# A sixth block of modulation rows on TensorE, a ring of four from the V product on, and a tenth pair of buffers

## The diff under test

The last of the six blocks (the second half of the scale of the second norm) leaves VectorE and becomes eight "scale" steps of 1 MB on TensorE beside the KV product, two for each chunk of w_in; the 16 gate steps are spread over KV and Q1, two for each chunk, where twelve stood in KV and four in Q1. ScalarE copies the sums, TensorE turns them into columns in eight small matmuls, and VectorE adds the bias. From the V product on the ring has four slots, and the pair of the other two is loaded with weights of the first job; a new buffer, `extra`, is a tenth pair, and it is issued ahead of the first chunk of Q1. Four tables of slot numbers are loaded after the last summed row, into the room of silu_c. VectorE's sums in the output product are 15, 12, 5 and 0 rows in place of 15, 15, 12 and 6. The small matmuls for the table of jobs stand inside the first job's gate product.

```diff
+DVE_HALVES = 5
...
-        (KV_, 1): [("qT", 0)], (Q1_, 0): [("convsum",)], (Q1_, 1): [("kT",)], (Q1_, 2): [("convsq",)], (V_, 2): [("qT", 1)],
+        (KV_, 1): [("qT", 0)], (Q1_, 0): [("scale_cols",)], (Q1_, 1): [("kT",), ("convsum",)], (Q1_, 2): [("convsq",)], (V_, 2): [("qT", 1)],
...
             if g == KV_:
-                seq += [("gate", 3 * c + i) for i in range(3)]
-            elif g == Q1_ and c < 2:
-                seq += [("gate", 12 + 2 * c + i) for i in range(2)]
+                seq += [("gate", 2 * c), ("gate", 2 * c + 1), ("scale", 2 * c), ("scale", 2 * c + 1)]
+            elif g == Q1_:
+                seq += [("gate", 8 + 2 * c), ("gate", 9 + 2 * c)]
...
-             (2, 2): [("half", 4)], (3, 1): [("half", 5)], (3, 2): [("shift",), ("logits", 0), ("logits", 1), ("logits", 2)]}
+             (2, 2): [("half", 4)], (3, 2): [("shift",), ("logits", 0), ("logits", 1), ("logits", 2)]}
...
+NARROW, NARROW_SLOTS = NUMBER["win", V_, 0], 4
+PLACE = [(n - NPRE) % (PRE_SLOTS if n < NARROW else NARROW_SLOTS) for n in range(NPRE)]
+EARLIER = [max((m for m in range(n) if PLACE[m] == PLACE[n]), default=n - PRE_SLOTS) for n in range(NPRE)]
...
+        extra = sb("extra", [P, 2 * CH])
...
-        job_pairs += [nT_all[:, 0:2 * CH], big[:, TT * D:2 * TT * D], once[:]]
+        job_pairs += [nT_all[:, 0:2 * CH], big[:, TT * D:2 * TT * D], once[:], extra[:]]
-        first_pairs = (0, 1, 8, 2, 3, 6, 7, 4, 5, 0, 1, 2)
-        next_pairs = (3, 4, 5, 0, 1, 2, 3, 4, 5, 0, 1, 2)
+        first_pairs = (9, 0, 1, 8, 2, 3, 6, 7, 4, 5, 0, 1)
+        next_pairs = (2, 3, 4, 5, 0, 1, 2, 3, 4, 5, 0, 1)
...
             for n, (kind, *at) in enumerate(CHUNK_STEPS):
-                sp.wait_ge(slot_free, n + 1)
+                if n == NARROW + NARROW_SLOTS:
+                    sp.wait_ge(slot_free, used_chunk(NARROW - 1))
+                    sp.dma_start(job_pairs[3], weights[5 // 4][FIRST_EXPERT, 5 % 4]).then_inc(job_landed[3], 16)
+                if n == NUMBER["win", Q1_, 0]:
+                    sp.dma_start(job_pairs[first_pairs[0]], weights[0][FIRST_EXPERT, 0]) \
+                        .then_inc(job_landed[first_pairs[0]], 16)
+                sp.wait_ge(slot_free, used_chunk(EARLIER[n]))
...
-            for i in (5, 2, 0, 1, 3, 4, 6, 7, 8, 9, 10, 11):
+            for i in (6, 3, 1, 2, 4, 7, 8, 9, 10, 11):
...
                 elif s == 8:
-                    sp.wait_ge(half_free, 8)
+                    sp.wait_ge(half_free, 2 + DVE_HALVES)
                     sp.wait_ge(gatedT_done, 1)
-                    sp.wait_ge(half_step, HALF_SLOTS + 6 * KT)
+                    sp.wait_ge(half_step, HALF_SLOTS + DVE_HALVES * KT)
...
+                elif kind == "scale":
+                    c = step[1]
+                    if c == 0:
+                        pe.wait_ge(modcol_saved, 8)
+                    for i in range(2):
+                        for h in range(2):
+                            at = 64 * h + 32 * i
+                            mm = pe.matmul(T[at:at + 32, :], silu_c[:, 2 * c + i, :],
+                                           slot(n)[:, (2 * i + h) * N:(2 * i + h + 1) * N],
+                                           start=(c == 0), stop=(c == KT // 2 - 1))
+                    mm.then_inc(slot_free, 1)
+                elif kind == "scale_cols":
+                    pe.wait_ge(scale_row, 1)
+                    for q in range(8):
+                        mm = pe.matmul(T[:, q:q + 1], modrow[:, 0, q % 4 * P:(q % 4 + 1) * P],
+                                       k_("pick")[:, q // 4:q // 4 + 1], start=True, stop=True)
+                    mm.then_inc(scale_col, 1)
...
-                    if m == 1 and first:
-                        table()
-                    elif m == 1:
+                    if m == 1 and not first:
...
+                        if first and m == 0 and i == 4:
+                            table()
...
             copy(vtok[:, 2:4], ps[:, 2:4, SEQ:N]).then_inc(v_saved, 1)
+            act.wait_ge(slot_free, used_chunk(NUMBER["scale", KT // 2 - 1]))
+            copy(modrow[:, 0, :], T).then_inc(scale_row, 1)
...
             finish_heads(N)
 
+            dve.wait_ge(scale_col, 1)
+            tt(modcol[:, 4, 8:16, 0], T[:, 0:8], par("b_scale"), ALU.add).then_inc(scale_added, 1)
...
             for g in range(4):
-                sum_rows((15, 15, 12, 6)[g])
+                sum_rows((15, 12, 5, 0)[g])
...
-    nc = bacc.Bacc("TRN2", target_bir_lowering=False, num_devices=1)
+    nc = bacc.Bacc("TRN2", target_bir_lowering=False, num_devices=1, dynamic_dma_scratch_size=4096)
```

More of the change, by code:

```diff
@@ L116 @@
 SCHEDULE = make_schedule()
-CHUNK_STEPS = [s for s in SCHEDULE if s[0] in ("mod", "wout", "gate") or (s[0] == "win" and s[2] % 4 == 0)]
+CHUNK_STEPS = [s for s in SCHEDULE if s[0] in ("mod", "wout", "gate", "scale") or (s[0] == "win" and s[2] % 4 == 0)]
 NPRE = len(CHUNK_STEPS)
 NUMBER = {s: n for n, s in enumerate(CHUNK_STEPS)}
+NARROW, NARROW_SLOTS = NUMBER["win", V_, 0], 4
+PLACE = [(n - NPRE) % (PRE_SLOTS if n < NARROW else NARROW_SLOTS) for n in range(NPRE)]
+EARLIER = [max((m for m in range(n) if PLACE[m] == PLACE[n]), default=n - PRE_SLOTS) for n in range(NPRE)]
+LANDINGS = [PLACE[:n + 1].count(PLACE[n]) for n in range(NPRE)]
 def constants():
@@ L144, in constants @@
         "slots": one * np.arange(BLK)[None],
[L145 to L148, removed]
         "jobno": one * np.arange(JOBS)[None],
         "sel": (p % 32 == np.arange(2)[None]),
+        "pick": (p % 32 == 0) & (p // 64 == np.arange(2)[None]),
         "spread": (p == 32 * (np.arange(N) // P)[None]),
@@ L161, in constants @@
         "cos": cosd, "sin": sind,
+        "slots_n": one * (np.arange(P) % BASE)[None],
+        "slots_m": one * (np.arange(P) % REST)[None],
+        "slots_w": one * (REST + np.arange(P) % BASE)[None],
+        "slots_0": one * (BLK + np.arange(P) % REST)[None],
     }
@@ L171 @@
               ("conv", 4 * (CW + 1)), ("w_sT", 4 * P), ("qk_gain", 2 * HD), ("sink", NH), ("rbias", NE),
-              ("gm_gb", 2 * N), ("wr", KT * NE)]
+              ("gm_gb", 2 * N), ("wr", KT * NE), ("b_scale", 8)]
 PARAM_AT, PARAMS = {}, 0
@@ L180 @@
 CONST_COLS = CONST_AT["cos"][0]
+LAST_COLS = CONST_AT["slots_n"][0]
 def build(nc, x, ctx, params, consts, b_half, b_gate, w_mix, w_half, w_gmod, w_in, w_out, w_gate, w_up, w_down, out):
@@ L208, in build @@
         neg_sink = sb("neg_sink", [P, NH])
-        wr_scaled = sb("wr_scaled", [P, KT, NE])
         stat = sb("stat", [P, 8])
@@ L224, in build @@
         heads = rope_heads[:, 1024:2048]
+        job_slots = silu_c[:].rearrange("p k n -> p (k n)")
+        wr_scaled = late[:, 0:KT * NE].rearrange("p (k e) -> p k e", k=KT)
         def k_(name):
             at, n = CONST_AT[name]
+            if at >= LAST_COLS:
+                return job_slots[:, at - LAST_COLS:at - LAST_COLS + n]
             if at >= CONST_COLS:
@@ L314, in build @@
         shift_done = sem("shift_done")
+        scale_row, scale_col, scale_added = sem("scale_row"), sem("scale_col"), sem("scale_added")
         gate_bias_in, gate_saved = sem("gate_bias_in"), sem("gate_saved")
@@ L356, in build @@
         dve_step, spread_saved = sem("dve_step"), sem("spread_saved")
-        first_kind = sem("first_kind")
+        first_kind, slots_in = sem("first_kind"), sem("slots_in")
         block = stack.enter_context(nc.Block())
-        def place(n):
-            return (n - NPRE) % PRE_SLOTS
         def slot(n):
-            return ring[:, place(n), :]
+            return ring[:, PLACE[n], :]
         def used_chunk(n):
@@ L404, in _ @@
             sp.dma_start(ident, consts[:, 0:P]).then_inc(const_in, 16)
+            weights = (w_gate, w_up, w_down)
             for n, (kind, *at) in enumerate(CHUNK_STEPS):
-                sp.wait_ge(slot_free, n + 1)
+                if n == NARROW + NARROW_SLOTS:
[5 more added lines that the diff above has]
+                sp.wait_ge(slot_free, used_chunk(EARLIER[n]))
                 if kind == "mod":
@@ L413, in _ @@
                     src = w_out[at[0] * 4 + at[1]]
+                elif kind == "scale":
+                    src = w_half[DVE_HALVES * KT + 2 * at[0]:DVE_HALVES * KT + 2 * at[0] + 2].rearrange("k p n -> p k n")
                 else:
                     src = w_gmod[at[0]]
-                sp.dma_start(slot(n), src).then_inc(landed[place(n)], 16)
+                to = slot(n).rearrange("p (k n) -> p k n", k=2) if kind == "scale" else slot(n)
+                sp.dma_start(to, src).then_inc(landed[PLACE[n]], 16)
                 if n == PRE_SLOTS - 1:
                     sp.dma_start(const[:, P:], consts[:, P:CONST_COLS]).then_inc(table_in, 16)
-            weights = (w_gate, w_up, w_down)
-            for i in (5, 2, 0, 1, 3, 4, 6, 7, 8, 9, 10, 11):
+            for i in (6, 3, 1, 2, 4, 7, 8, 9, 10, 11):
                 s = first_pairs[i]
@@ L423, in _ @@
                     sp.wait_ge(slot_free, used(U_))
```

(36 more changed lines are left out.)

## The program it belongs to

```python
mod_l = jnp.split((silu_c @ w_mod + b_mod)[:, None, :], 6, axis=-1)     # D = 2048, six vectors of 2048
n_l = modulate(rmsnorm(x, norm_mix_g), mod_l[0], mod_l[1])
n_c = modulate(rmsnorm(ctx, norm_mix_g), mod_c[0], mod_c[1])
z_l = n_l @ w_in                                                       # seven groups of 512 columns
...
h_l = x + mod_l[2] * out_l
m_l = modulate(rmsnorm(h_l, norm_ffn_g), mod_l[3], mod_l[4])            # shift, scale
h_l = h_l + mod_l[5] * grouped_moe(m_l, ...)                            # 16 experts, top 2, all f32
```

## Where the time went without the edit

| what | value |
|---|---|
| median of 3 runs | 1449.94 us |
| time of the profiled execution | 1452.63 us |
| span of the profiled execution | 1450.8 us |
| TensorE matmul busy | 1297.9 us (89%) |
| VectorE busy | 427.2 us (29%) |
| moved by DMA, mean rate | 559.57 MB, 386 GB/s |
| chain that ended last | PE 59%, DMA 33%, DVE 3%, issue 2% |
| mean granted clock of TensorE | 0.971 |

### One profiled run, no edit

The page is one execution under the profiler, slowest core; times in us unless marked ns, Lnnn a source line. Parts: engine busy times, 40 slices in busy tenths (PEclk is TensorE's granted clock), DMA queues, the critical chain, the costliest instruction groups (busy, mean ns, idle before and its releaser), DMA issues.

```text
span 1450.8 us, 20436 instructions
## 1 busy us (share of the span) xinstructions
PE 1297.9 (89%) x8678; PEld 619.2 (43%) x8679; DVE 427.2 (29%) x804; ACT 206.9 (14%) x482; POOL 74.9 (5%) x138
## 2 busy tenths in 40 slices
PE   3999999999999996999999999998887877888757
PEld 1656544555454464433632543442432442343223
DVE  2122596777566430202111201121111111111102
ACT  3100101244101142100200110110110110011001
POOL 0012100121132000000000000000000000000000
PEclk9999999999999998999999999999999999999988
DMA  9899868766898899999999999999999999999995
GB/s 392 367 419 389 325 258 329 299 231 240 320 375 344 347 409 394 428 426 385 428 427 419 413 425 428 403 427 427 430 429 428 429 428 428 428 429 428 428 426 243
DMA packets 57019, 559.57 MB, mean 386 GB/s; under 512 B 6640, under 2 KB 6768, under 8 KB 19952
## 3 DMA queue, kind: packets, MB, share of 16 engines
q1 hardware_dynamic: 42048, 502.25, 83.1%
q0 software_dynamic: 14320, 52.01, 9.6%
q10 hardware_dynamic: 576, 4.19, 0.7%
HBM read 556.34 MB, written 2.10 MB: 385 GB/s over the span
## 4 chain that ended last, share of the span: by engine, by line
PE 59%; DMA 33%; DVE 3%; issue 2%; ACT 1%; DVEq 0%; POOL 0%; SPq 0%; ACTq 0%; POOLq 0%
DMA ring<-w_gate_dram 11%; DMA ring<-w_up_dram 11%; PE ps L890 9%; PE ps L599 9%; PE ps L895 9%; PE ps L857 5%; PE ps L914 5%; DMA big<-w_up_dram 4%; DMA ring<-w_half_dram 3%; PE ps L920 3%; PE ps L593 3%; PE ps L711 2%; PE ps L604 2%; DMA ring<-w_in_dram 2%; DMA big<-w_gate_dram 2%
## 5 line engine op out<-in xcount | busy, mean ns | idle before, releaser
L1619 DVE TENSOR_TENSOR big<-ps,big 128x1024 f32<-128x1024 f32 x60 | 70.7, 1219 | 313.3 <-PE ps L843 168.3
L895 PE MATMUL ps<-ring,big 128*64 128x512 f32 x560 | 132.9, 608 | 21.7 <-DMA ring<-w_up_dram 10.6
L599 PE MATMUL ps<-ring,big 128*128 128x512 f32 x320 | 146.9, 601 | 2.5 <-DMA ring<-w_in_dram 2.5
L1254 DVE SCALAR_TENSOR_TENSOR once<-ring,silu_c,once 128x1024 f32<-128x1024 f32 x96 | 123.2, 1283 | 69.8 <-DMA ring<-w_half_dram 64.5
L857 PEld LDWEIGHTS ps<-probs,big 128*128 128x128 f32 x1024 | 119.5, 192 | 44.2 <-issue 37.5
L857 PE MATMUL ps<-probs,big 128*128 128x96 f32 x1024 | 130.0, 280 | 1.9 <-DVE probs L1623 1.9
L890 PE MATMUL ps<-ring,early 128*32 128x256 f32 x1408 | 91.4, 407 | 37.0 <-DMA ring<-w_up_dram 18.3
L711 PE MATMUL ps<-ring,big 128*128 128x512 f32 x240 | 105.0, 593 | 0.0
L599 PEld LDWEIGHTS ps<-ring,big 128*128 128x128 f32 x320 | 59.2, 192 | 72.2 <-issue 66.9
L895 PEld LDWEIGHTS ps<-ring,big 128*64 128x64 f32 x560 | 36.2, 137 | 104.2 <-issue 66.9
L890 PEld LDWEIGHTS ps<-ring,early 128*32 128x32 f32 x1408 | 44.5, 115 | 84.3 <-issue 27.5
(11 more groups left out here) (315 smaller groups left out, 1128.9 us busy)
## 6 DMA issues: line engine op xcount, KB each, us to landing
ring<-w_down_dram SPq DMA_DIRECT2D x48, 2048.0 KB, 22.2
ring<-w_up_dram SPq DMA_DIRECT2D x46, 2048.0 KB, 22.2
ring<-w_gate_dram SPq DMA_DIRECT2D x33, 2048.0 KB, 19.8
ring<-w_half_dram POOLq DMA_DIRECT2D x96, 512.0 KB, 6.8
big<-w_up_dram SPq DMA_DIRECT2D x18, 2048.0 KB, 19.6
ring<-w_mix_dram SPq DMA_DIRECT2D x32, 1024.0 KB, 11.3
late<-w_down_dram SPq DMA_DIRECT2D x16, 2048.0 KB, 22.4
big<-w_gate_dram SPq DMA_DIRECT2D x15, 2048.0 KB, 22.1
```

Source lines behind the costliest of these rows:

```text
L599: mm = pe.matmul(ps[:, b + t, :], nT[:, k, t * P:(t + 1) * P], w, start=(k == 0), stop=(k == KT - 1))
L895: mm = pe.matmul(out_b[1][REST * f:REST * (f + 1), :], rows[1][:, k, :], w[:, kk, f * N:(f + 1) * N], start=(k == 0), stop=(k == KT - 1))
L1254: stt(total, half_slots[:, m % HALF_SLOTS, :], silu_c[:, m % KT, 0:1], total, ALU.mult, ALU.add) \
L1619: tt(y, Yb[:, 2 * h:2 * h + 2, :].rearrange("p a n -> p (a n)"), y, ALU.add).then_inc(summed, 1)
```

## Measured

The edit cost 0.59% of the run time.

| | time, median | ratio to the kernel before |
|---|---|---|
| kernel before, timed beside it | 1449.93 us (8 runs, 1446.41 to 1455.71) | 1 |
| changed kernel | 1459.26 us (8 runs, 1456.69 to 1461.38) | 1.0059, 95% interval 1.0043 to 1.0075 |

The account below looks back on a forecast made before the run. The prediction took TensorE's own work to bound the kernel where the change acts: 1449.9 + 7.2 (scale steps) + 1.95 (column matmuls) - 1.95 (fold) - 0.4 (wait) = 1456.7 us. It predicted 1456.5 us, range 1449.0 to 1462.0.

Parts of the forecast that it names:

- the sum: Whole kernel: 1449.9 + 7.2 + 1.95 - 1.95 - 0.4 = 1456.7 us, from scale steps, column matmuls, vanished fold and vanished wait.
- TensorE's own work sets the end: Where the change acts, TensorE sets the pace: busy 25.00 of 25 us in the output product, DMA at only 301 GB/s.
- The chain of waits stays on TensorE until 973.84 us: Profile's chain of waits: it first passes from TensorE to the weight transfers at 973.84 us.
- Bytes brought forward are worth nothing here: Before the streaming limit: buffers refill to the same level, so moving 8.4 MB of rows and two pairs forward buys little.
- A scale step costs 0.90 us, eight cost 7.2 us: Added scale steps: three gate steps take 2.71 us, so four matmuls take 0.90 us and eight steps add 7.2 us.
- Column matmuls and vanished fold cancel: Eight small column matmuls are sized like the fold at L550, 1.95 us, which goes away.
- the wait of 0.4 us ahead of the fold: Output product: TensorE's one wait for VectorE's row sums, ahead of the sixth fold; its vanishing returns 0.4 us.
- Two things may add some us: KV fetches 5 MB per chunk of w_in instead of 4; the tenth pair precedes Q1's first chunk in the same queue.
- the danger I named: The tenth pair going ahead of the first chunk of Q1 in the same queue may add some us.
- The stall of 11.40 us behind the first job: At 549.75 us, put down by the profile to nothing it shows; no term of the sum changes it.
- its rival reading: Stall at 549.75 us: second job waits for weights; bytes forward remove it, about 1445.3 us; faster by over 0.2%: 0.18.
- A quieter VectorE gives back one or so: A quieter VectorE, and fewer constants loaded early, may give back one us or so; not in the sum.

## Afterwards

### Why the prediction was right in its result and wrong on the way there

The prediction said 1456.5 us within 1449 to 1462, slower; the changed kernel took 1459.26 us beside 1449.93 us, 9.3 us more (ratio 1.0059, interval 1.0043 to 1.0075), where the sum had 6.8 us. The main cause of the outcome is that TensorE sets the pace up to some 970 us and the change lengthened its path: 7.1 us of scale and gate steps, 1.9 us of column matmuls, and 9.1 us around one new wait for VectorE with the low clock behind it (6.1 and 6.5 us in two further traces with the same order of steps). Given back were 2.4 us (fold and its wait) and 6.8 us (a shorter stall for code). The two terms that were in no sum, +9.1 and -6.8, nearly cancel, and that the total came out close is luck to this extent.

Point by point:

- **TensorE's own work sets the end: right.** From the start of the second job to the end it took 889.65 us before, 889.47 us after, and 887.2 to 890.3 us in six further kernels. The kernel before with 32 small matmuls added at its start got there 11.5 us earlier (549.64 instead of 561.15 us) and took 890.3 us from there, so an earlier TensorE ended earlier by as much.
- **The chain of waits stays on TensorE until 973.84 us: misread.** In the kernel before it runs over the transfers of w_half rows ahead of the sixth fold, from 402.62 to 474.81 us, the longest piece being `447.71 11.56 DMA ring<-w_half_dram` (start us, length us, what). It cost TensorE only the 0.4 us of waiting at the fold, so the sum wasn't hurt, but those rows were just in time: with the sixth block back on VectorE and the rest as changed, they came 3.7 us too late.
- **Bytes brought forward are worth nothing here: right.** With the sixth block put back on VectorE (8.4 MB behind the KV product again) the part behind the second job's start took 887.3 us; at 428 GB/s the bytes alone would have been 19.6 us. That part is at first limited by TensorE (920 to 960 us: 39.37 of 40 us busy at 409 GB/s). That the buffers are full there is an inference from these two numbers.
- **A scale step costs 0.90 us, eight cost 7.2 us: right.** The 24 steps took 21.68 us where 16 took 14.54 us, 7.1 us more. A step, eight records, took 0.86 to 0.93 us, while four records of full width with as many columns take 1.72 us, which would be 3.4 us for eight: the step's four matmuls go to four different groups of 32 columns of the array. The Trainium skill, "TensorE: Matmul & The Clock Gate", "Part 3: Packing small matmuls — row/col tiling", states that such tiles run at the same time; this trace agrees.
- **Column matmuls and vanished fold cancel: right in size** (1.88 us against 1.95 us), and the wait of 0.4 us ahead of the fold went too.
- **"Two things may add some us", 5 MB a chunk in KV and the tenth pair ahead of Q1: wrong place.** TensorE waited for no transfer between 175 and 480 us. It waited 7.0 us for VectorE at the first attention head and then lost 2.1 us at the low clock (0.66 granted in 280 to 290 us). The step that failed is that I read the diff for what it adds to queues and not for the order of VectorE's work: the column sums of the convolution moved behind one more chunk, from 241.3 to 255.7 us, VectorE sums eight rows of w_half between them and the first head, and in the kernel before there was next to no slack (no wait there, but the probabilities were ready only some 0.2 us early, an estimate). With the column sums alone put back the wait went away and the kernel took 1453.19 us, 6.1 us less. With the tenth pair alone issued at 254.5 us, just ahead of those rows, the wait grew to 12.3 us and the time to 1466.16 us: the danger I named exists, but where the change puts the pair (217.4 us) it costs nothing.
- **The stall of 11.40 us behind the first job was held constant in the sum, and its rival reading was that the second job waits for weights: both wrong.** The second job's first weights were issued at 530.83 us and landed 11.6 us later, at 542.4 us, before TensorE stopped at 549.75 us. What it waits for is its own code: three packets of the instruction queue fall into the 11.40 us, one into the 4.64 us of the changed kernel. 32 tiny matmuls at the start of the kernel before, where TensorE has nothing to do, cut the stall to 4.75 us and the time to 1444.17 us (ratio 0.9964, interval 0.9940 to 0.9989); the same 32 in the changed kernel brought back a stall of 11.15 us with three packets. The table of jobs, which the change also moved, has no part in it: with its matmuls put back the stall was 5.54 us. The Trainium skill, "Runtime: NRT & Kernel Launch", "Instruction fetch mechanics", states that code is refilled in blocks of 16 KiB, 256 instructions, and that a taken branch whose target isn't loaded waits for a fetch. On the size of a block the traces agree: 61 packets carried 1.00 MB, 16.4 KB each. By that page the change's 64 more matmuls and 64 more weight loads are half a block, an estimate of 8 KB, which shifts where the loop lies in its block.
- **A quieter VectorE gives back one or so: not shown.** The last output chunk and routing took 1.5 us less (28.20 instead of 29.74 us), but VectorE was as busy in them (17.86 and 17.81 us), and the granted clock was 1.00 instead of 0.94. The kernel before with the 32 matmuls added took 28.13 us for them at a clock of 1.00, and the changed kernel with the column sums put back 30.80 us at 0.89.

At equal stalls the change costs more than the 9.3 us. With the short stall in both (the kernel before with the 32 matmuls, and the changed kernel) it is 1459.26 - 1444.17 = 15.1 us, with the long stall in both (the kernel before, and the changed kernel with the 32 matmuls, 4 runs) 1462.59 - 1449.93 = 12.7 us. What stays open is which of TensorE's code addresses needs the extra two packets; the traces show their number, not their address. Open is also what makes the clock fall in one execution of a stretch and not in another.

### What to carry to other kernels

When a diff moves a step of one engine, follow the engine that waits for it down its own list of work: here one position in TensorE's order, on top of the added steps, put VectorE 14 us behind where TensorE was 7 us behind, and the cost appeared at a wait that the diff doesn't touch. Bytes loaded early bought nothing here, since a stage limited by TensorE stood between them and the stage limited by transfers. Before a piece of one trace that is a few per cent shorter is put down to the change, look at the granted clock in it, and at the same piece in another kernel that leaves it alone. And before a difference of half a per cent is put down to a change, compare the stalls behind taken branches and count the instruction packets in them: this kernel, with its dynamic loops, carries some 6 us that depend on the length of the code ahead.

### What the runs showed of the hardware

- A jump out of the first job's branch into the loop cost TensorE 4.64 to 5.59 us with one code packet and 10.12 to 11.40 us with three, while the DMA engines moved some 420 GB/s of weights; 32 small matmuls ahead of all other TensorE code switched between the two, in one direction in one kernel and in the other direction in the other.
- With a 2 MB transfer in one queue issued just ahead of them, 512 KB transfers of another queue kept VectorE waiting 13.0 us instead of 7.8, and TensorE 12.3 us instead of 7.0 (4.8 in two other traces); the 2 MB take 5.0 us at the measured rate. Rows of w_half issued in the same stretch landed after 4.6 us (one row) to 9.0 us (median of three) without that transfer, and after 11.6 and 15.8 us (medians of two) with it.
- A wait of TensorE of 7.0 us was followed by 2.1 us lost to the low clock, waits of 4.8 us by 1.3 and 1.7 us, and one of 3.7 us by 3.6 us: here a wait of TensorE cost more than its length.
